# Down-projection sums of a gated FFN: evicted from PSUM by ScalarE, added to the residual by an accumulating DMA

## What was changed

In the loop over units 1 to 10, ScalarE copies each finished down block from PSUM into a new SBUF buffer `part_h` (2 MB, in the space of `xb_lo`, which is idle then), with the norm factor of the token as `scale`. GpSimd waits for each copy, frees the PSUM bank by a semaphore increment, and issues a DMA that adds 256 KB of `part_h` to `h`: 8 of them in each unit. VectorE no longer adds those blocks, and no longer multiplies `conv` by the factor row in any of the 11 units. The last unit's down product, behind the loop, is still added by VectorE, now with the factor in the same instruction, after a wait until all DMAs have landed.

```diff
+        with ExitStack() as early:
+            part_h = sb("part_h", [P, N_BLK, TT, BLK], scope=early)
...
+                with pool.Fori(1, UNITS) as u:
+                    for j in range(N_BLK):
+                        for t in range(TT):
+                            pool.wait_ge(down_out, DOWN_PARTS * ((UNITS - 1) * l + u - 1) + (TT * j + t + 1))
+                            if j < 2:
+                                pool.sem_inc(acc_free[j], 1)
+                            else:
+                                pool.sem_inc(t_done, 1)
+                            pool.dma_start(h[:, t, j * BLK:(j + 1) * BLK], part_h[:, j, t, :],
+                                           accum_op=ALU.add).then_inc(down_added, 16)
+                    pool.wait_ge(down_added, 16 * DOWN_PARTS * ((UNITS - 1) * l + u))
+                    pool.sem_inc(parts_free, 1)
...
+                    def down_part(j):
+
+                        if j < 2:
+                            block_ready(act, l, b0 + 2 + j, v)
+                        else:
+                            halves_used(act, l, m0 + 17 + 2 * j, v)
+                        if j == 0:
+                            act.wait_ge(parts_free, (UNITS - 1) * l + u)
+                        for t in range(TT):
+                            src = acc[(b0 + j) % 2][:, t, :] if j < 2 else tps[:, 2 * (j - 2) + t, :]
+                            copy(part_h[:, j, t, :], src, ACT.Copy, scale=rstd["ffn"][:, t:t + 1]).then_inc(
+                                down_out, 1)
+
                     if with_down:
-                        go(17, 24)
+                        go(17, 19)
+                        down_part(0)
+                        go(19, 21)
+                        down_part(1)
+                        go(21, 23)
+                        down_part(2)
+                        go(23, 24)
+                        down_part(3)
...
-                    dve.wait_ge(silu_done, 2 * UNITS * l + 2 * u + 1)
-                    dve.tensor_tensor(conv[:, :, :], *by_row(conv[:, :, :]), ALU.mult).then_inc(silu_done, 1)
...
-                        go(17, 19)
-                        add_down(0)
-                        go(19, 21)
-                        add_down(1)
-                        go(21, 23)
-                        add_down(2)
-                        go(23, 24)
-                        add_down(3)
+                        go(17, 24)
...
+                dve.wait_ge(parts_free, (UNITS - 1) * (l + 1) + 1)
                 for j in range(N_BLK):
-                    add_block(l, bd + j, j, None, True)
+                    add_block(l, bd + j, j, rstd["ffn"])
```

More of the change, by code:

```diff
@@ L172, in build @@
     ROWS_G = 3 * KT + PKT
+    DOWN_PARTS = N_BLK * TT
     with ExitStack() as ctx:
@@ L199, in build @@
         xa = (x_both[:, :, 0, :], x_both[:, :, 1, :])
-        xb = (sb("xb_hi", [P, KT, S], F32R), sb("xb_lo", [P, KT, S], F32R))
+        xb_hi = sb("xb_hi", [P, KT, S], F32R)
+        with ExitStack() as early:
+            part_h = sb("part_h", [P, N_BLK, TT, BLK], scope=early)
+        xb = (xb_hi, sb("xb_lo", [P, KT, S], F32R))
         h = sb("h", [P, TT, D])
@@ L347, in build @@
         h_part = sem("h_part")
+        down_out = sem("down_out")
+        down_added = sem("down_added")
+        parts_free = sem("parts_free")
         LAT_Q, LAT_KV = 0, LKT
@@ L1437, in _, with add_block @@
                         steps(l, 49 + i, 50 + i)
-                def add_block(l, b, j, v, finished):
-                    block_ready(dve, l, b, v)
+                def add_block(l, b, j, factor=None):
+                    block_ready(dve, l, b)
                     for t in range(TT):
                         hb = h[:, t, j * BLK:(j + 1) * BLK]
[L1444 to L1448, removed]
+                        if factor is None:
+                            ins = dve.tensor_tensor(hb, acc[b % 2][:, t, :], hb, ALU.add)
+                        else:
+                            ins = dve.scalar_tensor_tensor(hb, acc[b % 2][:, t, :], factor[:, t:t + 1], hb, ALU.mult,
+                                                           ALU.add)
+                        ins.then_inc(acc_free[b % 2], 1)
+                    dve.wait_ge(acc_free[b % 2], BLOCKS * l + 2 * (b // 2 + 2))
+                    dve.sem_inc(h_ready, 1)
                 def out_job(j):
@@ L1454, in _ @@
                 steps(l, 59, 64)
-                add_block(l, BL["out"], 0, None, True)
+                add_block(l, BL["out"], 0)
                 steps(l, 64, 66)
@@ L1458, in _ @@
                 steps(l, 66, 68)
-                add_block(l, BL["out"] + 1, 1, None, True)
+                add_block(l, BL["out"] + 1, 1)
                 steps(l, 68, 70)
@@ L1462, in _ @@
                 steps(l, 70, 76)
-                add_block(l, BL["out"] + 2, 2, None, True)
+                add_block(l, BL["out"] + 2, 2)
                 steps(l, 76, 78)
@@ L1466, in _ @@
                 steps(l, 78, 84)
-                add_block(l, BL["out"] + 3, 3, None, True)
+                add_block(l, BL["out"] + 3, 3)
                 steps(l, 84, 86)
@@ L1550, in gated @@
                         dve.sem_inc(t_done, 4)
-                        dve.wait_ge(silu_done, 2 * UNITS * l + 2 * u + 2)
+                        dve.wait_ge(silu_done, UNITS * l + u + 1)
                         dve.scalar_tensor_tensor(conv[:, :, :], up_f[:, :, :], 0.5, conv[:, :, :], ALU.mult,
                                                  ALU.mult).then_inc(g_done, 1)
[L1555 to L1562, removed]
                     if with_down:
```

## The computation

```python
def conv_gated_ffn(x, w_up, conv_w, conv_b, w_down):
    gu = x @ w_up
    gate, up = gu[..., :D_FF], gu[..., D_FF:]
    gate = causal_depthwise_conv(gate, conv_w, conv_b)
    return (jax.nn.silu(gate) * up) @ w_down
...
for i in range(DEPTH):          # DEPTH = 2
    ...
    h = h + conv_gated_ffn(rms_norm(h, norm_ffn_g[i]), w_up[i], conv_w[i], conv_b[i], w_down[i])
    gate = jax.nn.sigmoid(rms_norm(h, norm_ple_g[i]) @ w_ple_gate[i])
    h = h + (p[i] @ w_ple[i]) * gate
```

## The kernel as it stood

| of the kernel before | |
|---|---|
| median time of the runs | 2181.23 us |
| span of the profiled execution | 2179.3 us |
| TensorE busy (matmul) | 2168.1 us, 99% |
| VectorE busy | 1500.1 us, 69% |
| ScalarE busy | 1046.6 us, 48% |
| GpSimd busy | 45.3 us, 2% |
| mean granted TensorE clock | 0.999 of full speed |
| waits of TensorE that the view of waits lists | 2.1 us and 0.4 us, one each |
| 1 MB weight load, issue to landing | 4.9 us median |
| VectorE add of a 128x512 block from `acc` to `h` | 682 ns median, x112 |
| VectorE add of a 128x512 block from `tps` to `h` | 686 ns median, x80 |
| VectorE multiply of `conv` by `rstd_row`, 128x1024 | 1.22 us, once a unit |

### Profiler output for the unedited kernel

The page is one execution under the profiler, slowest core; times in us unless marked ns, Lnnn a source line. Parts: engine busy times, 40 slices in busy tenths (PEclk is TensorE's granted clock), DMA queues, the critical chain, the costliest instruction groups (busy, mean ns, idle before and its releaser), DMA issues.

```text
span 2179.3 us, 32163 instructions
## 1 busy us (share of the span) xinstructions
PE 2168.1 (99%) x11646; PEld 1881.8 (86%) x11646; DVE 1500.1 (69%) x1919; ACT 1046.6 (48%) x1339; POOL 45.3 (2%) x110
## 2 busy tenths in 40 slices
PE   9999999999999999999999999999999999999998
PEld 8898888888888888888898988888888888888886
DVE  6797567676677766676557975767766677766764
ACT  6555544444444444445554654444444444443554
POOL 2000000000000000000000000000000000000011
PEclk9999999999999999999999999999999999999999
DMA  8645565555655555555556455555555555555562
GB/s 265 213 136 175 185 203 188 187 187 183 202 192 186 194 178 192 192 175 200 181 180 181 136 186 189 191 193 192 192 174 191 193 195 190 192 191 187 179 213 97
DMA packets 233292, 406.45 MB, mean 187 GB/s; under 512 B 14828, under 2 KB 50268, under 8 KB 233096
## 3 DMA queue, kind: packets, MB, share of 16 engines
q1 hardware_dynamic: 231976, 402.72, 55.9%
q0 software_dynamic: 512, 1.76, 0.3%
q10 hardware_dynamic: 736, 1.07, 0.1%
HBM read 403.42 MB, written 2.10 MB: 186 GB/s over the span
## 4 chain that ended last, share of the span: by engine, by line
PE 99%; issue 0%; ACT 0%; POOL 0%; DVE 0%; POOLq 0%; ACTq 0%
PE acc L1887 16%; PE tps L1887 16%; PE acc L1706 12%; PE acc L1708 12%; PE acc L1707 12%; PE tps L1897 8%; PE acc L1897 8%; PE tps L1707 4%; PE tps L1708 4%; PE tps L1706 4%; PE tps L1763 1%; PE acc L1793 1%; PE tps L2062 0%; PE tps L1697 0%; PE tps L2036 0%
## 5 line engine op out<-in xcount | busy, mean ns | idle before, releaser
L1107 DVE TENSOR_TENSOR w_lo<-raw,w_hi 128x1024 fp32r<-128x1024 f32 (+1 forms) x768 | 920.2, 1217 | 444.2 <-ACT w_hi L934 309.1
L934 ACT ACTIVATE w_hi<-raw 128x1024 fp32r<-128x1024 f32 x508 | 529.4, 1059 | 664.4 <-PE acc L1887 129.7
L1887 PE MATMUL acc<-xa,w_hi 128*128 128x512 f32 x1536 | 366.0, 391 | 0.0
L1887 PE MATMUL tps<-xa,w_hi 128*128 128x512 f32 x1536 | 361.2, 390 | 0.0
L663 ACT ACTIVATE w_hi<-raw 128x1024 fp32r<-128x1024 f32 (+1 forms) x259 | 261.2, 1041 | 154.7 <-PE acc L1708 127.1
L1887 PEld LDWEIGHTS tps<-xa,w_hi 128*128 128x128 f32 x1536 | 285.3, 188 | 57.2
L1887 PEld LDWEIGHTS acc<-xa,w_hi 128*128 128x128 f32 x1536 | 283.7, 188 | 56.2 <-DVE h L1444 0.4
L1706 PE MATMUL acc<-w_hi,xb_hi 128*128 128x512 f32 x560 | 220.5, 394 | 0.0
L1708 PE MATMUL acc<-w_lo,xb_hi 128*128 128x512 f32 x560 | 218.1, 389 | 0.0
L1707 PE MATMUL acc<-w_hi,xb_lo 128*128 128x512 f32 x560 | 217.9, 389 | 0.0
L1897 PEld LDWEIGHTS acc<-xa,w_lo 128*128 128x128 f32 x1536 | 192.7, 191 | 5.1
(11 more groups left out here) (235 smaller groups left out, 2308.6 us busy)
## 6 DMA issues: line engine op xcount, KB each, us to landing
raw<-in_w_up SPq DMA_DIRECT2D x176, 1024.0 KB, 4.9
raw<-in_w_down SPq DMA_DIRECT2D x88, 1024.0 KB, 4.9
raw<-in_w_out SPq DMA_DIRECT2D x32, 1024.0 KB, 5.0
raw<-in_w_ple_gate SPq DMA_DIRECT2D x32, 1024.0 KB, 4.9
raw<-in_w_in SPq DMA_DIRECT2D x21, 1024.0 KB, 5.3
raw<-in_w_ukv SPq DMA_DIRECT2D x8, 1024.0 KB, 5.5
raw<-in_w_in SPq DMA_DIRECT2D x8, 864.0 KB, 4.7
raw<-in_w_uq SPq DMA_DIRECT2D x6, 1024.0 KB, 5.5
```

Source lines behind the costliest of these rows:

```text
L934: copy(w_hi[:, half_of(m), :], raw[:, c % RAW_SLOTS, (m % 2) * HALF:(m % 2 + 1) * HALF], ACT.Copy).then_inc(hi_done, 1)
L1107: dve.tensor_tensor(w_lo[:, half_of(m), 0:n], raw[:, c % RAW_SLOTS, at:at + n], w_hi[:, half_of(m), 0:n].bitcast(F32), ALU.subtract).then_ ...
L1887: ins = pe.matmul(dst, hi[:, k * BLK + n * P:k * BLK + (n + 1) * P], x_both[:, kt, :, :].rearrange("p a s -> p (a s)"), start=kt == 0, sto ...
```

## Forecast, written ahead of the run

TensorE was taken to bound the kernel, busy 2168.1 of 2179.3 us. Zero gain from VectorE, hidden copies and DMAs, and a stall of about +2 us in sum behind the loops gave 2183 us, range 2179 to 2193.

## Timing with the edit

The kernel now needs 1.4% more time.

The changed kernel takes 2210.77 us (median of 4 runs, 2210.09 to 2212.05) against 2181.22 us: ratio 1.0136, 95% interval 1.0124 to 1.0149, about 29.6 us slower. The profiled execution has a span of 2208.0 us, 28.7 us more than before, and a mean granted clock of 0.993 against 0.999.

What follows compares the result with a forecast made beforehand.

Steps and rivals of the forecast that it cites:

- TensorE bounds the kernel, so taking 136 us from VectorE gains nothing: Unit loops: TensorE is busy 2168.1 of 2179.3 us, so removing VectorE's 160 adds and 22 multiplies, some 136 us, gains zero.
- ScalarE's copies are hidden: Unit loops: 160 added copies of an estimated 0.55 us, 88 us on an engine busy 48%, cost no time.
- The DMA traffic is hidden: Unit loops: 42 MB more beside 403 MB add 6 points of DMA engine time; weight loads still land early.
- The upper bound given: DMA engines: three times the 6 points scaled by bytes, if an accumulating add costs three transfers.
- One place is tight, once in each layer: Behind the unit loop: VectorE's first add waits for the last unit's DMAs, stalling 0 to 2 us a layer, about +2 in sum.
- The last DMA lands near 2053.5 in layer 2: Behind layer 2's loop: landing near 2053.5 if accumulating takes a plain DMA's 3.2 us; the add, at 2052.76, may slip about 1.2 us.
- The rival named: Loop's end: eight serial 5 us DMAs take 40 us, VectorE's add some 18 us late, twice: about 2215 us; slower by over 0.2%: 0.30.

## Afterwards

### Why the prediction was wrong

The prediction was 2183 us with a range to 2193; the kernel took 2210.77 us, 29.6 us more than before. The main cause: behind each layer's unit loop TensorE waits 12.3 us for a subtraction on GpSimd that the diff doesn't touch, because the added DMA issues and the wait for their landing were placed ahead of it in GpSimd's program order. The two waits sum to 24.4 us, and TensorE's lower clock behind them cost 4.2 us more: 28.6 of the 28.7 us between the profiled executions. With the subtraction moved ahead of that landing wait alone, the kernel took 2196.56 us; with the subtraction ahead of the last two DMA issues as well, and ScalarE's rounded copy back inside the last down block, 2187.82 us; and with VectorE waiting only for the DMAs of each block as well, 2182.42 us, with all added DMAs and copies still there.

- **TensorE bounds the kernel, so taking 136 us from VectorE gains nothing.** Right. VectorE's busy time fell by 119 us (less than the forecast's sum of single durations, since the records of instructions that follow each other overlap: one add took 0.68 us and two together 1.29), and 660 us of the unit loop held the same 3513 matmuls before and after.
- **ScalarE's copies are hidden.** Right, with some luck in the size. One copy took 0.69 us and not 0.55, which makes 110 us for 160 of them; two in a row took 1.27, and overlap with their neighbours brought the growth of ScalarE's busy time down to 89 us, where 88 were forecast. At 51% of the span ScalarE held up no matmul in the unit loops.
- **The DMA traffic is hidden.** Right in effect, too low in size: 6 points of the DMA engines' time for the 42 MB were forecast by bytes, and 10.6 were measured (10.9% less the 0.3% before). The upper bound given, three times those 6 points, held. Weight loads of the up product went from 4.9 to 6.3 us, and the view of TensorE's waits names none of them.
- **"One place is tight, once in each layer": VectorE's first add.** This is the step that failed. The place in time was right, the instruction wasn't. The prediction followed only the wait that the diff adds on VectorE, and not what each in-order engine does next behind the added work. On GpSimd that next instruction made an operand of TensorE's very next product, and in the kernel before it had a slack of 0.33 us (it ended at 2046.09, and the first weight load of that product began at 2046.42); on ScalarE it was the copy that feeds the subtraction. With that copy alone put back in its old place the kernel still took 2211.05 us, since GpSimd's landing wait ended later. The diff shows neither step as a changed line: in the full diff the subtraction stands below the new loop, unchanged, and the copy isn't in it at all. The whole term of 24.4 us is missing from the sum.
- **The last DMA lands near 2053.5 in layer 2, just in time for VectorE's add, by the 3.2 us of a plain DMA of 256 KB.** Off: the median of the accumulating ones was 6.2 us, and the last of layer 2 took 7.7 us in the changed kernel. With both steps in their old places this gave VectorE a stall that moved TensorE by 3.3 us in sum in the profiled execution; letting VectorE wait for each block's own DMAs won 5.4 us in medians. Forecast was about 2: the mechanism exists, and was under-sized.
- **The rival named, 2215 us by DMAs that queue one behind the other.** It came near the number for a wrong reason. The rival has eight DMAs one after another in 40 us. In layer 2's last unit the first was issued at 2046.0 and the last, issued at 2062.82, had landed by 2070.56, in 24.6 us; pairs were issued 5.4 us apart, and no landing took over 9.5 us. What cost was the last landing, waited for in the wrong place.
- **The clock** was in no term. Each gap of 12 us cost a further 2.1 us, since TensorE's granted clock, 0.50 of full speed when it went on, was back at 1.00 only about 4 us later: 4.2 us in all.

The Trainium skill, "PSUM — Partial Sum Buffer", section "Engine vs sequencer instructions", says that the queues of ScalarE, VectorE and GpSimd are strict FIFO. The trace agrees: the subtraction, whose inputs were ready at 2063.17, began at 2070.87.

### What to carry to other kernels

When work is given to an engine that is nearly idle, its busy share (here 2%) says nothing on its slack: list what that engine still does behind the inserted instructions, look up when each of those ended before and when its result was used, and put the blocking wait behind them. A wait for a DMA's landing in the stream of an engine delays everything below it, so place it at the last point where the data or the buffer is needed, and wait for each piece by itself. Inside the unit loop the same order cost nothing; the seam behind the loop, where the engine has another job for the next stage, is where to look first.

### What the runs showed of the hardware

- Accumulating DMAs from SBUF to SBUF took more of the DMA engines' time than their bytes suggest: 42 MB took 10.6% of the DMA engines' time where 402.72 MB of weight loads took 54.6%, which is 0.25 against 0.136 points per MB, 1.9 times. With weight loads beside them, landing took 4.4 us at least, 6.2 in the median and 9.5 at most.
- The Trainium skill, "DMA: Bandwidth & Descriptors", section "Anatomy of one DMA — SWDGE (gpsimd) path", fits a DMA issued from GpSimd as about 2.0 us plus bytes / 436e3; by it 256 KB would take an estimated 2.6 us. The traces show 3.2 us for the plain DMA and 6.2 us for the accumulating ones, and here the measurement decides.
- TensorE idle for 1.75 us kept its clock at 1.00; idle for 5.4 us and for 12.3 us, it went on at 0.50. The two short gaps together raised TensorE's busy time by about 5.6 us, with matmuls at the lower clock for about 5 us behind each; the two long ones raised it by 4.2 us, with about 4 us each. In these four gaps the cost of the clock didn't grow with the gap.
